# Mixture-of-experts decoder step: the order in which 32 experts are visited, by index or by token count

### What does this kernel compute?

```python
def moe(h, p):
    xt = h.reshape(-1, D)                                   # 320 tokens x 1024
    logits = (xt @ p['w_router']).astype(F32) + p['b_router'].astype(F32)
    topv, topi = lax.top_k(logits, TOP_K)                   # 4 of 32
    wts = jax.nn.softmax(topv, axis=-1)
    ...
    def run(args):
        tok, w, e = args
        xb = xpad[tok]
        gu = xb @ p['w_gu'][e] + p['b_gu'][e]
        gate = jnp.minimum(gu[:, :D_FF], SWIGLU_LIMIT)
        up = jnp.clip(gu[:, D_FF:], -SWIGLU_LIMIT, SWIGLU_LIMIT)
        act = (up + 1.0) * gate * jax.nn.sigmoid(SWIGLU_ALPHA * gate)
        return (act @ p['w_down'][e] + p['b_down'][e]).astype(F32) * w[:, None]
    ...
    out = jnp.zeros((N + 1, D), F32).at[tok_slot].add(yb.reshape(P, D))
```

### What was edited?

A key of 32 times the token count less the index is computed for every expert, with large distinct offsets in place of the index for experts 0 and 1. The rank of an expert is the number of keys above its own. A constant row gives the rank that belongs at each place: 0, 1, then 30, 2, 29, 3, ... and 31 last. The place of each expert and the tables of blocks are then worked out by one matmul group (`cum`); the earlier search for the expert with the fewest tokens and its own matmul group (`steps`) are gone. The loop itself is unchanged.

```diff
 ROUNDS = -(-NT // SLOTS)
 
 MAX_BLOCKS = NE + NT * TOPK // SLOTS
+FIXED = 2
+LIGHT = [NE - 2 - i for i in range((NE - FIXED) // 2)]
+HEAVY = [FIXED + i for i in range((NE - FIXED) // 2)]
+RANK_AT = list(range(FIXED)) + [r for pair in zip(LIGHT, HEAVY) for r in pair][:NE - FIXED - 1] + [NE - 1]
+assert sorted(RANK_AT) == list(range(NE))
 
 
 AT_EXPERT = 64
...
     put("round_start", np.tile(np.repeat(-1.0 - SLOTS * np.arange(ROUNDS), NE), (P, 1)).astype(np.float32))
     put("number", i[:, None].astype(np.float32))
     put("rounds", np.tile(np.arange(1, ROUNDS) * SLOTS + 0.5, (P, 1)).astype(np.float32))
+    number = np.arange(NE)
+    ahead = np.where(number < FIXED, 1e5 * (FIXED - number), -number)
+    put("ahead_row", np.tile(ahead, (P, 1)).astype(np.float32))
+    put("ahead", ahead[:, None].astype(np.float32))
+    put("rank_at", np.tile(RANK_AT, (P, 1)).astype(np.float32))
     return np.concatenate(cols, 1), at, (keep, late, cond_at, route_at)
 
 
...
             for i in range(3):
                 mm(out[0:NE, 128:129], mask[:, i, :], ones[:, 0:1], i == 0, i == 2)
             for i in range(3):
-                last = mm(out[0:1, 160:160 + NE], ones[:, 0:1], mask[:, i, :], i == 0, i == 2)
+                last = mm(out[0:NE, 160:160 + NE], ones[:, 0:NE], mask[:, i, :], i == 0, i == 2)
             last.then_inc(full_sem("pos"), 1)
-
-            def list_steps():
-
-                pe.wait_ge(steps_ready, 1)
-                out = claim(pe, SIDE, "steps")
-                mm(out[0:NE, 0:NE], ones[0:1, 0:NE], step_row[0:1, 0:NE], True, True)
-                mm(out[0:NE, NE:NE + 1], step_row[0:1, 0:NE], ones[0:1, 0:1], True, True)\
-                    .then_inc(full_sem("steps"), 1)
 
             LANES = [slice(SLOTS * c, SLOTS * c + SLOTS) for c in range(GROUPS)]
 
...
             pe.wait_ge(sel_ready, 1)
             gather(0)
 
-            list_steps()
             pe.wait_ge(reached_ready, 1)
             out = claim(pe, SIDE, "cum")
             mm(out[0:NE, 0:1], reached[0:NE, 0, :], plan[0:NE, 0:1], True, True)
-            mm(out[0:1, NE:2 * NE], plan[0:NE, 0:1], reached[0:NE, 1, :], True, True)
-            mm(out[0:1, 2 * NE:3 * NE], const("number", NE), reached[0:NE, 2, :], True, True)\
+            mm(out[0:NE, 1:2], reached[0:NE, 1, :], plan[0:NE, 0:1], True, True)
+            mm(out[0:NE, 2:3], reached[0:NE, 1, :], const("number", NE), True, True)
+            mm(out[0:1, NE:2 * NE], plan[0:NE, 0:1], reached[0:NE, 0, :], True, True)
+            mm(out[0:1, 2 * NE:3 * NE], const("number", NE), reached[0:NE, 1, :], True, True)\
                 .then_inc(full_sem("cum"), 1)
 
             pe.wait_ge(hgT_copied, 1)
...
 
             pe.wait_ge(begun_ready, 1)
             out = claim(pe, SIDE, "list")
-            mm(out[0:1, P:P + N_LIST], plan[0:NE, 0:1], begun[0:NE, :], True, True)
-            mm(out[0:1, 2 * P:2 * P + N_LIST], const("number", NE), active[0:NE, :], True, True)\
+            mm(out[0:1, P:P + N_LIST], by_place[0:NE, 1:2], begun[0:NE, :], True, True)
+            mm(out[0:1, 2 * P:2 * P + N_LIST], by_place[0:NE, 2:3], active[0:NE, :], True, True)\
                 .then_inc(full_sem("list"), 1)
             gate_up_quarter(1, 0, landed_count)
 
...
                 rows2(j, half)
 
             dve.wait_ge(late_in, 16)
-            step(dve.memset(least_row[0:1, :], -4.0 * NT))
-            dve.tensor_scalar(least_row[0:1, 2:NE], pp[0:1, 162:160 + NE], -1.0, None, ALU.mult)
+            step(dve.tensor_scalar(key[0:NE, 0:1], pp[0:NE, 128:129], float(NE), const("ahead", NE), ALU.mult, ALU.add))
+            step(dve.scalar_tensor_tensor(key_row[0:NE, :], pp[0:NE, 160:160 + NE], float(NE),
+                                          const("ahead_row", NE), ALU.mult, ALU.add))
             dve.tensor_tensor(plan[0:NE, 2:1 + ROUNDS], pp[0:NE, 128:129].to_broadcast([NE, ROUNDS - 1]),
                               const("rounds", NE), ALU.is_gt).then_inc(free_sem("pos"), 1)
             dve.wait_ge(*drained("pos"))
             step(dve.tensor_reduce(plan[0:NE, 1:2], plan[0:NE, 2:1 + ROUNDS], AX, ALU.add))
             step(dve.tensor_scalar(plan[0:NE, 0:1], plan[0:NE, 1:2], 1.0, None, ALU.add))
 
-            step(dve.max(least8[0:1, :], least_row[0:1, :]))
-            step(dve.max_index(least_ix[:], least8[0:1, :], least_row[0:1, :]))
-            step(dve.tensor_copy(step_row[0:1, 2 * NE:2 * NE + 1], least_ix[:, 0:1]))
-            least = step_row[0:1, 2 * NE:2 * NE + 1]
-            step(dve.scalar_tensor_tensor(step_row[0:1, 0:NE], iota[0:1, 0:NE], least, iota[0:1, 0:NE],
-                                          ALU.is_gt, ALU.subtract))
-            step(dve.tensor_scalar(step_row[0:1, NE:2 * NE], iota[0:1, 0:NE], least, -float(NE),
-                                   ALU.is_equal, ALU.mult))
-            step(dve.tensor_tensor(step_row[0:1, 0:NE], step_row[0:1, 0:NE], step_row[0:1, NE:2 * NE], ALU.add))
-            dve.tensor_scalar(step_row[0:1, 0:NE], step_row[0:1, 0:NE], -1.0, float(NE - 1), ALU.mult, ALU.min)\
-                .then_inc(steps_ready, 1)
-            dve.wait_ge(*own(steps_ready))
-            turn_gathered(0, True)
-            dve.wait_ge(*full("steps"))
-            step(dve.tensor_copy(step_of[0:NE, 0:1], bank("steps")[0:NE, NE:NE + 1]))
-            dve.tensor_scalar(reached[0:NE, 0, :], bank("steps")[0:NE, 0:NE], step_of[0:NE, 0:1], None, ALU.is_ge)
-            dve.tensor_scalar(reached[0:NE, 1, :], iota[0:NE, 0:NE], step_of[0:NE, 0:1], None, ALU.is_ge)\
-                .then_inc(free_sem("steps"), 1)
-            dve.wait_ge(*drained("steps"))
-            dve.tensor_scalar(reached[0:NE, 2, :], iota[0:NE, 0:NE], step_of[0:NE, 0:1], None, ALU.is_equal)\
+            step(dve.tensor_scalar(key_row[0:NE, :], key_row[0:NE, :], key[0:NE, 0:1], None, ALU.is_gt))
+            step(dve.tensor_reduce(key[0:NE, 1:2], key_row[0:NE, :], AX, ALU.add))
+            step(dve.tensor_scalar(reached[0:NE, 1, :], const("rank_at", NE), key[0:NE, 1:2], None, ALU.is_equal))
+            step(dve.tensor_tensor(key_row[0:NE, :], reached[0:NE, 1, :], iota[0:NE, 0:NE], ALU.mult))
+            step(dve.tensor_reduce(key[0:NE, 2:3], key_row[0:NE, :], AX, ALU.add))
+            dve.tensor_scalar(reached[0:NE, 0, :], iota[0:NE, 0:NE], key[0:NE, 2:3], None, ALU.is_ge)\
                 .then_inc(reached_ready, 1)
             dve.wait_ge(*own(reached_ready))
+            turn_gathered(0, True)
             dve.wait_ge(*full("cum"))
-            step(dve.tensor_copy(plan[0:NE, 1:2], bank("cum")[0:NE, 0:1]))
+            step(dve.tensor_copy(by_place[0:NE, 0:3], bank("cum")[0:NE, 0:3]))
             step(dve.tensor_scalar(ints[0:1, AT_LATER:AT_LATER + 1], bank("cum")[0:1, 2 * NE - 1:2 * NE], -1.0,
                                    None, ALU.add))
             dve.tensor_copy(ints[0:1, AT_ORDER:AT_ORDER + NE], bank("cum")[0:1, 2 * NE:3 * NE])
             dve.tensor_copy(ints[0:1, AT_BLOCKS:AT_BLOCKS + NE], bank("cum")[0:1, NE:2 * NE])\
                 .then_inc(free_sem("cum"), 1)
             dve.wait_ge(*drained("cum"))
-            step(dve.tensor_tensor(step_of[0:NE, 2:3], plan[0:NE, 1:2], plan[0:NE, 0:1], ALU.subtract))
-            step(dve.tensor_scalar(active[0:NE, :], iota[0:NE, 0:N_LIST], step_of[0:NE, 2:3], None, ALU.is_ge))
-            step(dve.scalar_tensor_tensor(active[0:NE, :], iota[0:NE, 0:N_LIST], plan[0:NE, 1:2], active[0:NE, :],
+            step(dve.tensor_tensor(by_place[0:NE, 3:4], by_place[0:NE, 0:1], by_place[0:NE, 1:2], ALU.subtract))
+            step(dve.tensor_scalar(active[0:NE, :], iota[0:NE, 0:N_LIST], by_place[0:NE, 3:4], None, ALU.is_ge))
+            step(dve.scalar_tensor_tensor(active[0:NE, :], iota[0:NE, 0:N_LIST], by_place[0:NE, 0:1], active[0:NE, :],
                                           ALU.is_lt, ALU.mult))
-            dve.tensor_scalar(begun[0:NE, :], iota[0:NE, 0:N_LIST], plan[0:NE, 1:2], None,
+            dve.tensor_scalar(begun[0:NE, :], iota[0:NE, 0:N_LIST], by_place[0:NE, 0:1], None,
                               ALU.is_ge).then_inc(begun_ready, 1)
             dve.wait_ge(*own(begun_ready))
             dve.wait_ge(top_exp, 1)
```

More of the change, by code:

```diff
@@ L298, in build @@
         T = Area(x1_at)
[L299 to L303, removed]
+        reached = T.take(2, NE)
+        key_row = T.take(NE)
+        key = T.take(3)
+        by_place = T.take(4)
         plan_row = T.take(N_LIST)
@@ L348, in build @@
         top_ix = sb("top_ix", [P, 3, 8], U32)
-        least_ix = sb("least_ix", [1, 8], U32)
         y_out = h2_tok
@@ L441, in build @@
         begun_ready = sem("begun_ready")
-        steps_ready = sem("steps_ready")
         reached_ready = sem("reached_ready")
```

### Where does the old version spend its time?

How to read it: one execution, slowest core, us unless ns; L and a number is a source line. 1 busy time by engine, 2 the same in 40 slices (tenths; PEclk the granted TensorE clock), 3 DMA queues, 4 the chain that set the end, 5 groups by cost and what they waited for, 6 DMA issues and landing times.

```text
span 1490.1 us, 40389 instructions
## 1 busy us (share of the span) xinstructions
PE 1325.7 (89%) x16345; PEld 719.5 (48%) x16346; DVE 668.6 (45%) x1478; ACT 221.0 (15%) x485; POOL 65.4 (4%) x118
## 2 busy tenths in 40 slices
PE   5998989999999889999999797978877979888996
PEld 3455656466666544544444343434433434444443
DVE  2444547456542645444454343424332534443445
ACT  2135532311111110000000000000000000000002
POOL 2021410000011000000000000000000000000000
PEclk8999999999999799999999999989888999999999
DMA  9955992950294679699999999999999998998983
GB/s 327 332 173 182 365 401 95 375 192 1 64 356 189 241 311 421 256 430 429 429 429 429 428 428 427 428 429 428 429 429 429 428 428 358 430 427 345 424 341 127
DMA packets 66779, 506.36 MB, mean 340 GB/s; under 512 B 6720, under 2 KB 6984, under 8 KB 39876
## 3 DMA queue, kind: packets, MB, share of 16 engines
q1 hardware_dynamic: 59220, 482.82, 78.9%
q0 software_dynamic: 7504, 22.80, 4.6%
HBM read 500.48 MB, written 5.11 MB: 339 GB/s over the span
## 4 chain that ended last, share of the span: by engine, by line
PE 67%; DMA 24%; DVE 5%; issue 2%; ACT 1%; SPq 0%; POOL 0%; DVEq 0%; ACTq 0%
PE psum L625 63%; DMA region<-in_w_down 12%; DMA ring<-in_w_down 9%; PE psum L870 2%; DMA ring<-in_w_gu 2%; DMA ring<-in_w_ada 1%; DVE rstd L1803 1%; DVE region L1408 1%; DVE small L1593 0%; PE psum L902 0%; DVE region L1553 0%; DVE small L1557 0%; DVE ring L1811 0%; DVE region L1923 0%; ACT region L2316 0%
## 5 line engine op out<-in xcount | busy, mean ns | idle before, releaser
L625 PE MATMUL psum<-ring,cT 128*32 128x256 f32 (+1 forms) x5344 | 348.6, 406 | 65.0 <-DMA ring<-in_w_gu 47.0
L625 PEld LDWEIGHTS psum<-ring,cT 128*32 128x32 f32 x5344 | 172.8, 115 | 225.4 <-issue 75.1
L625 PE MATMUL psum<-region 128*32 128x256 f32 (+8 forms) x3402 | 254.0, 398 | 22.7 <-DMA region<-in_w_down 16.1
L2076 DVE TENSOR_TENSOR region<-region,psum 128x1280 f32<-128x1280 f32 x108 | 160.7, 1488 | 251.6 <-PE psum L625 251.6
L625 PE MATMUL psum<-ring,region 128*32 128x256 f32 (+3 forms) x2752 | 210.7, 382 | 14.2 <-DMA ring<-in_w_down 11.7
L625 PEld LDWEIGHTS psum<-region 128*32 128x32 f32 (+5 forms) x3402 | 114.9, 115 | 141.2 <-issue 75.9
L625 PE MATMUL psum<-region,ring 128*128 128x320 f32 x576 | 166.1, 445 | 0.1
L625 PEld LDWEIGHTS psum<-ring,region 128*32 128x32 f32 (+2 forms) x2752 | 110.9, 118 | 99.2 <-issue 49.2
L625 PEld LDWEIGHTS psum<-region,ring 128*128 128x128 f32 x576 | 110.2, 195 | 50.3 <-issue 9.4
L625 PE MATMUL psum<-region,cT 128*32 128x256 f32 x1952 | 120.1, 387 | 11.9 <-DMA region<-in_w_gu 11.9
L2198 ACT ACTIVATE region<-psum 128x512 f32<-128x512 f32 (+9 forms) x175 | 79.0, 457 | 317.8 <-PE psum L625 227.2
(11 more groups left out here) (372 smaller groups left out, 836.1 us busy)
## 6 DMA issues: line engine op xcount, KB each, us to landing
ring<-in_w_gu SPq DMA_DIRECT2D x95, 2048.0 KB, 21.1
region<-in_w_gu SPq DMA_DIRECT2D x33, 2048.0 KB, 27.3
ring<-in_w_down SPq DMA_DIRECT2D x32, 2048.0 KB, 20.2
region<-in_w_down SPq DMA_DIRECT2D x32, 2048.0 KB, 16.7
ring<-in_w_in SPq DMA_DIRECT2D x9, 2048.0 KB, 17.0
ring<-in_cache_k SPq DMA_DIRECT2D x64, 256.0 KB, 4.3
ring<-in_cache_v POOLq DMA_DIRECT2D x64, 256.0 KB, 5.9
ring<-in_w_ada SPq DMA_DIRECT2D x8, 2048.0 KB, 13.6
```

The lines of the kernel that those rows point to most:

```text
L625: return pe.matmul(out, lhsT, rhs, start=start, stop=stop, skip_group_check=True)
L2076: dve.tensor_tensor(acc_pairs[:, r], acc_pairs[:, r], psum[:, B_SUM:B_SUM + GROUPS, 0:NT], ALU.add)\
```

### How long did it take before?

| | before |
|---|---|
| time, median of 3 (lowest to highest) | 1489.04 us (1485.4 to 1490.74) |
| the profiled execution, its span | 1491.79 us, 1490.1 us |
| granted TensorE clock, mean | 0.956 |
| PE / DVE / ACT busy | 89% / 45% / 15% |
| chain that ended last: PE, DMA, DVE | 67%, 24%, 5% |
| DMA, all bytes | 506.36 MB |
| rate in most slices of the expert loop | 427 to 430 GB/s |
| loads of `in_w_gu` and `in_w_down` | 128 and 64, 2048.0 KB each |

### What was expected?

The prediction took loading to bound the expert loop; 8 us less idle queue, 4.5 us at the end and perhaps 1 us of planning made 13.5 us saved, so 1476 us, range 1465 to 1485.

### What happened to the run time?

New time over old: 0.9939, so faster.

| | before | after |
|---|---|---|
| time, median of 7 (lowest to highest) | 1487.91 us (1485.4 to 1490.74) | 1479.99 us (1470.16 to 1485.4) |
| ratio to before, 95% interval | | 0.9939 [0.9909, 0.9968] |
| the profiled execution, its span | 1491.79 us, 1490.1 us | 1485.4 us, 1483.5 us |
| TensorE, expert 1's first matmul to the end of the last block | 538.30 to 1471.47: 933.2 us | 538.84 to 1464.83: 926.0 us |

The change saves about 8 us, 0.6%, where 13.5 were forecast; the interval runs from 4.8 to 13.5 us. The profiled execution of after is the slowest of its seven, so the loop (last row of the table) is the better base for reading the two traces: it is 7.2 us shorter.

The account below looks back on a forecast made before the run.

Parts of the forecast that it names:

- the alternation: Expert loop: order 1, 3 four times; three-block experts start while their units land, idle time remains, 25.6 us in sum.
- the end, 4.5 us: Loop end: last block ends about 8.5 us behind the last landing instead of 13, saving another 4.5 us.
- about 6.4 each: Load queue's idle time at each three-block expert that starts while its units land: four after, three of four before.
- a saving of 8 us of idle time: Load queue in the expert loop: idle time falls from 33.6 to 25.6 us.
- 1 us for the shorter planning chain: Planning ahead of the loop: the chain without its trip through TensorE gives perhaps 1 us.
- The other side: Expert loop: places full whenever a three-block expert begins; four idle 14.4 us each, 24 us more, time about 1508 us.

Follow-up runs that it names:

- one exchange at the front: Changed kernel with the old order, except three-block expert 3 (place 3) trades places with two-block expert 18 (place 18): 1483.21 us, ratio 0.995 to the kernel before.
- one at the end: Changed kernel with the old order, except three-block expert 31 (place 30) trades places with two-block expert 27 (place 26): 1479.35 us, ratio 0.993 to the kernel before.
- two exchanges: Changed kernel with the old order, except experts 3 and 18 trade places, and experts 31 and 27 too: 1478.17 us, ratio 0.9928 to the kernel before.

### Why the prediction had the direction right and its sum too large

**The main cause of the gain.** The time fell from 1487.91 to 1479.99 us because the order of the experts moved three-block experts away from two places where they cost most. In the old order one stood directly behind experts of two blocks and left the load queue idle for 14.4 us; and one stood just ahead of the last expert, so that the loop ended 11.2 us behind the last landing. After the change the four three-block experts idle the queue for 29.2 us in sum (34.4 before) and the loop ends 8.6 us behind the landing: 5.2 + 2.6 = 7.8 us against 7.2 by which the loop got shorter in the traces. With the old order in the changed kernel the time was that of before, 1490.15 against 1490.31 us. With only one exchange at the front the old order took 1483.21 us, with only one at the end 1479.35 us, both against the same 1490.31.

**Right: loading bounds most of the loop, and the idle time of the queue is what an order can change.** From 560 to 1440 us the DMA engines have a share of 0.99 or more in every 20 us outside these idle stretches, before and after. An order by falling token count, which puts the four three-block experts side by side, took 1516.82 us with 58 us of idle queue at them.

**Right: the alternation does not remove the idle time of a three-block expert.** The lookahead stays at three units, and all four still show an idle stretch of 6.8 to 8.2 us.

**Wrong in size: the end, 4.5 us.** Forecast was a loop that ends 8.5 us behind the last landing in place of 13. The 8.5 was right (8.6, and 8.9 in a second trace): TensorE falls some 0.7 us further behind with each expert of two blocks, and eight of them stand ahead of the last. The 13 was not: it took the last unit of the kernel before to land near 1458.5 us, and it landed at 1460.3, so the loop ended 11.2 us behind it. The change saves 2.6 us here.

**Wrong in size: "about 6.4 each", which made a saving of 8 us of idle time.** The 6.4 was the mean of 5.6 and 7.2 us, read from two stretches as if it were one quantity with noise. The two go with the clock. After a wait for its last unit TensorE either keeps the granted clock of 1.00, then 516 matmuls take 31.1 us and the queue idles 5.4 to 5.8 us (6.8 at the first of the four), or the clock reads 0.66 to 0.75 over some 5 us soon after, the 516 mostly take 32.4 to 32.8 us, and the queue idles some 7 us. In the first trace of the changed kernel all four had the lower clock: 29.2 us in place of 25.6, so 5.2 us were saved where 8 were forecast, as one of the three waits of the kernel before had kept the full clock. In a second trace of the same program all four had the full clock: 23.8 us of idle queue, 10.6 less than before, and with 2.3 us at the end its loop of 919.8 us was 13.4 shorter than before. That this is close to the forecast is chance: more idle time was saved than forecast, and less at the end. At equal clocks one such wait takes the place of the 14.4 us, which saves 14.4 - 7.2 = 7.2 us or 14.4 - 5.6 = 8.8 (an estimate from these rows). How many of the waits have the full clock in a median execution is not shown.

In stretches of half a microsecond behind the landing at 603.25 us the clock reads 1.00, then 0.50, then 1.00 again: the readings between are mixtures of 1.2 and 2.4 GHz.

The Trainium skill ("TensorE: Matmul & The Clock Gate", section "What's actually happening") says that the clock is halved by default and that activity releases it, and that its change falls at different points in different runs of one kernel. The two traces agree with the last of these: 65 matmuls in 5 us at 0.73 in one, 90 at 1.00 in the other, behind the same wait.

**Too large: 1 us for the shorter planning chain.** From VectorE's subtraction ahead of the softmax to expert 1's first matmul it is 538.30 - 498.80 = 39.5 us before and 538.84 - 499.86 = 39.0 after: 0.5 us. With the old order in the changed kernel there was no gain that the timing can show (ratio 0.9988 [0.9967, 1.001]).

**The other side did not come.** A loss of 24 us was named for the case that the places are full whenever a three-block expert begins. It did not happen here, because a one-block expert ahead of each makes it begin while its units still land; it is what the order by falling token count did, at about 14.5 us each.

### What carries over to other kernels?

Where loads bound a loop with uneven work, look for the stretches in which the load queue idles and for what TensorE does behind the last landing; only those can be won by an order. An item that outlasts the lookahead costs idle time wherever it stands: keep a light one ahead of each heavy one, and none just ahead of the end; two exchanges did that as well here as a full ranking. Take the end of the last load from its landing in the trace, not from its issue: the difference was 1.8 us of a 4.5 us term here. Before taking the mean of two readings, see whether the granted clock separates them.

### What did the runs show of the hardware that was not expected?

- The changed kernel took 1470.16 to 1485.4 us from run to run, and two traces of it show where: TensorE reached expert 1 at 538.84 us in one and at 530.21 in the other, 8.6 us apart ahead of anything that the change touches, and the loop took 926.0 and 919.8 us. About 2.5 us of it are there by 297 us and 6.2 more by 394 us. In between, three groups of 80 matmuls took 16.25, 16.63 and 15.27 us in the one, with a granted clock of 0.91, 0.91 and 0.97 in three 25 us stretches from 300 us, and 14.80 each in the other, at 1.00: this part goes with the clock too.
- The lower clock is not a matter of how long TensorE stood idle: ahead of the last landing of the second three-block expert it was idle for 2.97 us in one trace and 2.96 in the other, behind the same matmuls, and the 516 matmuls behind it took 32.41 us in one and 31.12 in the other. The same holds for the third and the fourth (2.96 us in both traces).
